# Reordering ScalarE's exponentials and TensorE's transpose banks in two full attentions

### What does this kernel compute?

```python
def attend(q_blk):
    logits = jnp.einsum("bqkgd,bskd->bkgqs", q_blk, k).astype(jnp.float32) * scale
    p = jax.nn.softmax(logits, axis=-1).astype(v.dtype)
    return jnp.einsum("bkgqs,bskd->bqkgd", p, v)
```

### What does the change do?

ScalarE's exponential of unit s moves from step s+1 to step s, behind the emptying of an older unit's second half and ahead of the pair's copy and of the emptying of another first half. In the first attention ScalarE's scaling also moves one step earlier, and VectorE takes the reciprocal of the sum ahead of the next maximum. There the value products of all pairs go to bank 6, and the transposes go to banks 4, 5 and 7 by turns; the second attention keeps its banks. The helper `t_bank(g)` replaces `4 + g % 2` at every place where a transpose group is written or read; these places are left out below.

```diff
+        tbanks, tbank_before, tbank_used = [], [], {}
+
+        def tgroup(who, bank=None):
+            g = len(tgroups)
+            bank = 4 + g % 2 if bank is None else bank
             t_counts[who] += 1
             tgroups.append((who, t_counts[who]))
-            return len(tgroups) - 1
+            tbanks.append(bank)
+            tbank_before.append(tbank_used.get(bank))
+            tbank_used[bank] = g
+            return g
+
+        def t_bank(g):
+
+            return tbanks[g]
 
         def wait_tbank(eng, g, l):
 
-            if g >= 2:
-                who, n = tgroups[g - 2]
+            if tbank_before[g] is not None:
+                who, n = tgroups[tbank_before[g]]
                 eng.wait_ge((t_freed_dve if who == "dve" else t_freed_act)[l], n)
...
                 if "q_rest" in more:
+                    u["product"] = ps[:, 6, 0:2 * P]
                     u["prob"] = a_probs[s % 3]
...
             later = LATER[b["n"]]
+            ring = itertools.cycle((4, 5, 7) if later else (4, 5))
             for s, begun, paired, tiles_of in dense_steps(b):
                 if not later:
-                    y += [tgroup("dve") for _ in tiles_of(s - 6)]
+                    y += [tgroup("dve", next(ring)) for _ in tiles_of(s - 6)]
                 for part, x in ((1, s - 2 - later), (0, s - 1 - later)):
                     if begun(x):
-                        units[x]["groups"].append((tgroup("dve"), units[x]["chunks"][4 * part:4 * part + 4]))
+                        units[x]["groups"].append((tgroup("dve", next(ring)), units[x]["chunks"][4 * part:4 * part + 4]))
...
                             u = units[s - 3 - later]
-                            if begun(s - 7 - later):
-                                pe.wait_ge(o_freed_dve[l], units[s - 7 - later]["o_count"])
+                            if begun(s - 7 + later):
+                                pe.wait_ge(o_freed_dve[l], units[s - 7 + later]["o_count"])
...
                         for s, begun, paired, _ in dense_steps(b):
-                            if later and begun(s - 2):
-                                x, c = s - 2, (s - 2) % U_MAX
+                            if later and begun(s - 1):
+                                x, c = s - 1, (s - 1) % U_MAX
                                 act.wait_ge(sums_set[l], x + 1)
                                 some = units[x]["prob"][:, 0:HALF]
                                 inc(act.activation(some, some, ACT.Copy, scale=rs[:, c:c + 1]), first_scaled[l])
-                            if begun(s - 1):
-                                exps(s - 1, u0)
                             if begun(s - 2 - later):
                                 high_part(s - 2 - later, 1)
+                            if begun(s):
+                                exps(s, u0)
                             if paired(s - 3 - later):
...
+                        if later and begun(s - 1):
+                            sum_inverse(s - 1)
                         if begun(s):
                             maxima(s, u0)
-                        if later and begun(s - 1):
-                            sum_inverse(s - 1)
```

More of the change, by code:

```diff
@@ L16 @@
 from contextlib import ExitStack
+import itertools
 import numpy as np
@@ L384, in build @@
         t_counts = {"dve": 0, "act": 0}
-        def tgroup(who):
+        tbanks, tbank_before, tbank_used = [], [], {}
+        def tgroup(who, bank=None):
+            g = len(tgroups)
+            bank = 4 + g % 2 if bank is None else bank
             t_counts[who] += 1
             tgroups.append((who, t_counts[who]))
-            return len(tgroups) - 1
+            tbanks.append(bank)
[4 more added lines that the diff above has]
+            return tbanks[g]
         def wait_tbank(eng, g, l):
-            if g >= 2:
-                who, n = tgroups[g - 2]
+            if tbank_before[g] is not None:
+                who, n = tgroups[tbank_before[g]]
                 eng.wait_ge((t_freed_dve if who == "dve" else t_freed_act)[l], n)
@@ L981, in value_transposes @@
                     for i, wi in enumerate(idx):
-                        ins = pe.transpose(ps[0:rows, 4 + g % 2, i * P:(i + 1) * P],
+                        ins = pe.transpose(ps[0:rows, t_bank(g), i * P:(i + 1) * P],
                                            window_tokens(p["windows"][wi], STRIDES[p["g"]] if "g" in p else 1),
@@ L1134, in transposes @@
                         for i, (m, c0, _) in enumerate(chunks):
-                            ins = pe.transpose(ps[0:m, 4 + g % 2, i * P:(i + 1) * P],
+                            ins = pe.transpose(ps[0:m, t_bank(g), i * P:(i + 1) * P],
                                                units[s]["prob"][:, c0:c0 + m], ident[:, :])
@@ L1230, in y_transposes @@
                     for c in range(BC):
-                        ins = pe.transpose(ps[:, 4 + g % 2, c * P:(c + 1) * P], y[:, c * P:(c + 1) * P], ident[:, :])
+                        ins = pe.transpose(ps[:, t_bank(g), c * P:(c + 1) * P], y[:, c * P:(c + 1) * P], ident[:, :])
                     inc(ins, t_ready[l])
@@ L1303, in _ @@
                                 for j in range(3):
-                                    ins = pe.transpose(ps[:, 4 + g % 2, j * P:(j + 1) * P],
+                                    ins = pe.transpose(ps[:, t_bank(g), j * P:(j + 1) * P],
                                                        arow[s][:, j * P:(j + 1) * P], ident[:, :])
@@ L1324, in _ @@
                                     for h in range(HEADS):
-                                        ins = pe.transpose(ps[0:QA, 4 + g % 2, h * P:(h + 1) * P],
+                                        ins = pe.transpose(ps[0:QA, t_bank(g), h * P:(h + 1) * P],
                                                            src[:, i % 2, h, :], ident[:, :])
@@ L1432, in _ @@
                                         twice = b_out[:, h, :, :].rearrange("p x c -> p (x c)")
-                                        ins = pe.transpose(ps[:, 4 + g % 2, j * P:(j + 1) * P], twice, ident[:, :])
+                                        ins = pe.transpose(ps[:, t_bank(g), j * P:(j + 1) * P], twice, ident[:, :])
                                     inc(ins, t_ready[l])
@@ L1605, in empty_values @@
                     empty_group(g, dst[0:rows, idx[0]:idx[0] + len(idx), :],
-                                ps[0:rows, 4 + g % 2, 0:len(idx) * P].rearrange("p (t c) -> p t c", c=P))
+                                ps[0:rows, t_bank(g), 0:len(idx) * P].rearrange("p (t c) -> p t c", c=P))
                 def merge_gate(count, bank, dst, ring, ahead=0):
@@ L1690, in _ @@
                                 g = b["prep"]["q", i]
-                                empty_group(g, aqT[0:QA, :, toks], ps[0:QA, 4 + g % 2, :].rearrange(heads_of, h=HEADS),
+                                empty_group(g, aqT[0:QA, :, toks], ps[0:QA, t_bank(g), :].rearrange(heads_of, h=HEADS),
                                             -SCALE_A)
@@ L1695, in _ @@
                                 inc(act.activation(ak_high[0:QA, :, toks],
-                                                   ps[0:QA, 4 + g % 2, :].rearrange(heads_of, h=HEADS), ACT.Copy), ak_set[l])
+                                                   ps[0:QA, t_bank(g), :].rearrange(heads_of, h=HEADS), ACT.Copy), ak_set[l])
                     u0, u1 = b["span"]
@@ L1704, in high_part @@
                             inc(act.activation(pt_slots[:, x % SLOTS, 0, 4 * part:4 * part + 4, :],
-                                               ps[:, 4 + g % 2, :].rearrange("p (j t) -> p j t", t=P), ACT.Copy), pt_high[l])
+                                               ps[:, t_bank(g), :].rearrange("p (j t) -> p j t", t=P), ACT.Copy), pt_high[l])
                         later = LATER[n]
                         for s, begun, paired, _ in dense_steps(b):
-                            if later and begun(s - 2):
-                                x, c = s - 2, (s - 2) % U_MAX
+                            if later and begun(s - 1):
+                                x, c = s - 1, (s - 1) % U_MAX
                                 act.wait_ge(sums_set[l], x + 1)
@@ L1757, in _ @@
                                             act.wait_ge(pv_done[l], values_done(pg_unit[pg - 2]))
-                                        empty_group(g, ptsb[:, pg % 2, :], ps[:, 4 + g % 2, :])
+                                        empty_group(g, ptsb[:, pg % 2, :], ps[:, t_bank(g), :])
                                     pg += 1
@@ L1801, in _ @@
                                 inc(act.activation(high[:, :, st * P:(st + 1) * P],
-                                                   ps[:, 4 + g % 2, 0:c * P].rearrange("p (c t) -> p c t", c=c),
+                                                   ps[:, t_bank(g), 0:c * P].rearrange("p (c t) -> p c t", c=c),
                                                    ACT.Copy), stack_high[l])
@@ L1981, in gated @@
```

(14 more changed lines are left out.)

### Where does the old version spend its time?

The page is one execution under the profiler, slowest core; times in us unless marked ns, Lnnn a source line. Parts: engine busy times, 40 slices in busy tenths (PEclk is TensorE's granted clock), DMA queues, the critical chain, the costliest instruction groups (busy, mean ns, idle before and its releaser), DMA issues.

```text
span 2700.4 us, 36391 instructions
## 1 busy us (share of the span) xinstructions
PE 2635.6 (98%) x13796; PEld 2212.1 (82%) x13796; DVE 1294.7 (48%) x2701; ACT 1040.3 (39%) x2138; POOL 895.6 (33%) x636
## 2 busy tenths in 40 slices
PE   7999999999999999999999999999999999999998
PEld 6688888878888888888887878888888888888887
DVE  4674466622443355543246834585234343555323
ACT  4484116511444525521226821174024445355111
POOL 3373421033333342223424734200333342322332
PEclk9999999999999999999999999999999999999999
DMA  5101110021111231111420011100211113211122
GB/s 174 37 9 28 49 46 20 1 63 46 43 47 43 69 92 40 31 49 43 159 68 8 9 39 48 46 11 3 68 40 51 47 44 86 74 40 30 49 102 93
DMA packets 201415, 138.02 MB, mean 51 GB/s; under 512 B 20968, under 2 KB 187496, under 8 KB 201208
## 3 DMA queue, kind: packets, MB, share of 16 engines
q1 hardware_dynamic: 186132, 128.84, 16.8%
q10 hardware_dynamic: 15112, 6.86, 0.9%
HBM read 120.77 MB, written 19.10 MB: 52 GB/s over the span
## 4 chain that ended last, share of the span: by engine, by line
PE 89%; DVE 5%; ACT 4%; issue 2%; DMA 1%; POOL 0%; ACTq 0%; POOLq 0%; DVEq 0%; SPq 0%
PE ps L961 24%; PE ps L924 10%; PE ps L926 10%; PE ps L925 10%; PE ps L1211 5%; PE ps L1150 4%; PE ps L1176 3%; PE ps L1027 3%; PE ps L1028 3%; PE ps L1029 3%; PE ps L1124 3%; PE ps L1125 2%; PE ps L1135 2%; ACT prob L1560 1%; PE ps L1456 1%
## 5 line engine op out<-in xcount | busy, mean ns | idle before, releaser
L2399 POOL CAST wh<-wraw 128x1024 fp32r<-128x1024 f32 (+3 forms) x148 | 167.5, 1132 | 1530.0 <-PE ps L926 758.6
L924 PE MATMUL ps<-xh,wh 128*128 128x512 f32 x1072 | 420.2, 392 | 2.2 <-ACT pt_split L1786 2.2
L926 PE MATMUL ps<-xh,wl 128*128 128x512 f32 x1072 | 417.4, 389 | 0.0
L925 PE MATMUL ps<-xl,wh 128*128 128x512 f32 x1072 | 417.2, 389 | 0.0
L2401 POOL TENSOR_TENSOR wl<-wraw,wh 128x1024 fp32r<-128x1024 f32 (+3 forms) x148 | 389.6, 2632 | 11.9
L961 PE MATMUL ps<-xh,wh 128*128 128x512 f32 x912 | 373.1, 409 | 2.6 <-DVE yl L2024 1.1
L961 PE MATMUL ps<-xh,wl 128*128 128x512 f32 x912 | 363.5, 399 | 0.0
L961 PE MATMUL ps<-xl,wh 128*128 128x512 f32 x912 | 362.7, 398 | 0.0
L1615 ACT ACTIVATE gs<-ps 128x512 f32<-128x512 f32 x96 | 57.0, 599 | 518.4 <-PE ps L926 515.2
L924 PEld LDWEIGHTS ps<-xh,wh 128*128 128x128 f32 x1072 | 201.3, 188 | 43.9 <-ACT pt_split L1786 3.0
L926 PEld LDWEIGHTS ps<-xh,wl 128*128 128x128 f32 x1072 | 201.2, 188 | 42.3
(11 more groups left out here) (308 smaller groups left out, 5213.0 us busy)
## 6 DMA issues: line engine op xcount, KB each, us to landing
wraw<-in_w_in_dram SPq DMA_DIRECT2D x128, 512.0 KB, 3.9
acc<-in_x_dram SPq DMA_DIRECT2D x16, 512.0 KB, 7.1
wraw<-in_w_branch_dram SPq DMA_DIRECT2D x64, 128.0 KB, 4.0
wraw<-in_w_out_dram SPq DMA_DIRECT2D x16, 512.0 KB, 3.5
dil_out<-cst ACTq DMA_DIRECT2D x96, 66.0 KB, 1.6
toep<-toep_row SPq DMA_DIRECT2D x16, 256.0 KB
xres<-acc SPq DMA_DIRECT2D x8, 512.0 KB, 2.6
acc<-xres SPq DMA_DIRECT2D x8, 512.0 KB, 6.8
```

Source lines behind the costliest of these rows:

```text
L924: pe.matmul(dst, ah, bh, start=i == 0, stop=False)
L925: pe.matmul(dst, ah, bl, start=False, stop=False)
L926: last = pe.matmul(dst, al, bh, start=False, stop=i == len(ks) - 1)
L2399: inc(pool.tensor_copy(high, raw), w_hi[l])
```

### What were the times without the change?

| What | Value |
|---|---|
| Median of 3 runs | 2698.17 us (2698.03 to 2700.34) |
| Profiled execution, its own time | 2702.24 us |
| Span of the profile | 2700.4 us |
| TensorE matmul busy | 2635.6 us, 98% |
| VectorE busy | 1294.7 us, 48% |
| ScalarE busy | 1040.3 us, 39% |
| GpSimd busy | 895.6 us, 33% |
| Granted TensorE clock | 0.999 of full speed |

### What did the forecast say?

The prediction took the overlap of VectorE's and ScalarE's in-order queues to set the pace: 32 x 1.6 us a pair is 51 us lost, less 6 for filling and draining, plus 45, giving 2743 us (2708 to 2762).

### Did it help?

Run time went up by 2.4%.

The changed kernel takes 2765.22 us (2763.86 to 2767.72, 5 runs) against 2699.02 us measured beside it, a ratio of 1.0242 (95% interval 1.0231 to 1.0253): 66.2 us slower. The forecast was 2743 us, 2708 to 2762.

A forecast was written before the change was run, and what follows sets the result against it.

The forecast's parts named there:

- the loop: Both full attentions: maximum, exponential, emptying, remainder, next maximum run within one step, 3.60 us; about 7.5 a pair with the copy.
- three terms of the sum: Losses of 0.9 us a pair in the second attention and 0.7 in the first, less 6 us for filling and draining.
- the size in the second attention: Second attention: a pair goes from 6.57 us to about 7.5, a loss of about 0.9 us a pair.
- the size in the first attention: First attention: a pair goes from 6.83 us to about 7.5, a loss of about 0.7 us a pair.
- the 6 us for filling and draining: Filling and draining of the attentions, where the loop isn't closed, were to give back some 6 us.
- nothing for the banks: Third transpose bank and single value bank: they relieve waits outside the loop, so they were given no gain.
- The other side: First attention: enough slack, so the earlier exponential only removes TensorE's 0.36 us wait a pair; 11.5 us saved, 2687 us; faster 0.14.

### Why was the prediction wrong in its size and right in its mechanism?

**The main cause.** The exponential of a step now stands in ScalarE's queue ahead of the emptying of an older half, and VectorE's next maximum stands behind the remainder of that half. So maximum, exponential, emptying, remainder and next maximum run one after the other in every step. With only the order of ScalarE and VectorE taken over from the change and the banks left as they were, the kernel took 2766.13 us against 2700.61 (ratio 1.0243); with only the banks, 2697.62 us. The whole loss is the order. In the second attention the exponential is all that moves in it, and a pair took 7.61 us instead of 6.43.

**Right: the loop, and that it sets the pace.** The forecast argued that the copy and the emptying behind the exponential would close this loop. The changed kernel's timeline shows every link starting as the one before it ends: 3.58 us in a step without a product and 3.86 with one in the second attention, 3.65 and 4.18 in the first. VectorE's wait for ScalarE's emptying rose by 68.5 us, the time by 66.2. With the exponential ahead only in every second step, those in which ScalarE copies a product, the kernel took 2711.71 us against 2699.44, and in the second attention nothing was lost (6.43 us a pair): a step in which the loop isn't closed takes VectorE's own 2.35 us there and makes up for the closed one, 3.89. With it ahead only in the other steps the kernel took 2723.43 us; the two halves lose 36.3 us together, not 66.2. The Trainium skill, "PSUM — Partial Sum Buffer", section "Engine vs sequencer instructions", says that the queues of ScalarE and VectorE are strictly first in, first out. This case's trace agrees: the emptying at 468.66 us had its data from 467.48 on and waited 1.18 us behind the exponential and the copy.

**Wrong: three terms of the sum.** The forecast of 45 us was 21 short of the measured 66: about 9 us by the second attention, 6 by the first and 6 by filling and draining.

**Wrong: the size in the second attention.** The forecast put the loss there at 0.9 us a pair: 7.5 less the 6.57 read from one pair. Measured were 7.61 less 6.43, which is 1.18. The pair that was read is one of those with a finished output to gate (6.57 us, against 6.28 for those between), so the time before was taken too long by 0.14 us. And the gating, which stands ahead of the maximum in every second pair and so inside the loop, wasn't in the sum: 7.77 us with it, 7.44 without.

**Wrong: the size in the first attention.** The forecast was 0.7 us a pair, which is the second attention's 7.5 less the 6.83 of one pair; measured were 7.83 less 6.94, which is 0.89. The sum of the second attention doesn't hold for the first. It left out the reciprocal, which the change puts between remainder and maximum (0.07 us from its start to that of the maximum, twice a pair). The step with a copy also took 1.63 us from the exponential to the emptying (1.23 to the copy, 0.40 on), where the forecast had 1.11 + 0.38; why the copy starts later there stays open.

**Wrong: the 6 us for filling and draining.** It was taken off without a row. From first to last maximum the four attentions grew by 65.7 us in all, filling steps included, and the measured loss is 66.2. What lies outside became 3.3 us shorter in the profiled executions, 1.8 of them ahead of the very first maximum, where the change had not begun; so there is no sign of the 6 us. Without that term and with both means, 32 x (0.89 + 1.18) is 66.2 us; that this agrees to 0.1 us is in part luck, as the steps of filling differ from the steady ones.

**Right: nothing for the banks.** They gain 0.13% (interval 0.04 to 0.22%) with the old order, by 0.11 us a pair in the first attention, and nothing visible beside the loop: 2765.22 us with them and 2766.13 without.

**The other side.** The forecast's way to a faster kernel was that the earlier exponential only takes away TensorE's wait of 0.36 us a pair. That didn't happen: the kernel became slower, and TensorE waits more. With the change, its waits for remainders ahead of the pair's product add up to 16.4 us in the first attention of layer 0, as the list of waits there shows (before, that list has no such wait).

```profile
PE ps L1226 <- DVE pt_slots L2141: 16.4, 14, 1.4
PE ps L1139 <- ACT prob L1575: 1.6, 2, 1.2
```

(The columns are microseconds in total, times and the longest.)

**What stays open.** That TensorE's bank waits alone explain the 7.99 us a pair of the second attention with the remainder put behind the maximum was read from that trace and not tried with a third bank there. In the first attention the exponential, the scaling and the reciprocal moved together and were not tried one by one. And the ring of three banks and the single bank for the products were only tried together.

### What carries over to other kernels?

When an instruction moves ahead in one engine's queue, follow a round trip: what it waits for, what now stands behind it, who waits for that, and whether the way comes back to the same place one step earlier than before. Add up the links of that loop from start to start, with everything that stands between two links in a queue, and compare it with the mean over all steady steps, not with one of them. Closed in every step, the loop cost its whole excess here. Closed in every second step it cost nothing in the second attention, where the open step caught up (2.35 us after 3.89), but 24.0 us in all where the open steps met other waits.

### What did the runs show of the hardware?

Records of neighbouring instructions of one engine overlap, so durations overstate a chain: VectorE's remainder lasts 0.69 us and the next maximum starts 0.61 us after the remainder's start (469.29 and 469.90); its reciprocal lasts 0.16 us and the maximum starts 0.07 us after the reciprocal's start (166.12 and 166.19). Between engines the handover is short in these rows: from the end of the emptying at 469.26 us to the start of the remainder at 469.29, 0.03 us. TensorE's matmuls were busy for 96% of the span instead of 98%, and its granted clock stayed at 0.999.
